# Four of twelve modulation chunks summed earlier in quarters, and the first attention logits issued ahead of two value blocks, in a fused two-network kernel

**Trace summary.** The page is one execution under the profiler, slowest core; times in us unless marked ns, Lnnn a source line. Parts: engine busy times, 40 slices in busy tenths (PEclk is TensorE's granted clock), DMA queues, the critical chain, the costliest instruction groups (busy, mean ns, idle before and its releaser), DMA issues.

```text
span 1653.2 us, 18332 instructions
## 1 busy us (share of the span) xinstructions
PE 1569.5 (95%) x7160; PEld 918.5 (56%) x7160; DVE 896.3 (54%) x1542; ACT 304.2 (18%) x641; POOL 110.2 (7%) x125
## 2 busy tenths in 40 slices
PE   4999999999999999999899899998989979999997
PEld 2445557478888644447665778545855643333332
DVE  1526964858977766855473764567584252111112
ACT  3112114011221200001171212001222312111110
POOL 1000001000000000001000000002131101010101
PEclk9999999999999999999999999999999979999999
DMA  9553432145454655347321899534733349999996
GB/s 334 197 182 124 153 128 103 52 152 201 156 204 157 225 203 191 140 178 266 113 74 60 302 345 327 211 113 157 203 102 128 139 180 380 411 411 410 410 411 244
DMA packets 138982, 350.28 MB, mean 212 GB/s; under 512 B 16025, under 2 KB 16321, under 8 KB 125841
## 3 DMA queue, kind: packets, MB, share of 16 engines
q1 hardware_dynamic: 119808, 315.68, 51.4%
q0 software_dynamic: 18176, 30.27, 5.6%
q10 hardware_dynamic: 912, 3.17, 0.5%
HBM read 371.28 MB, written 15.49 MB: 234 GB/s over the span
## 4 chain that ended last, share of the span: by engine, by line
PE 86%; DMA 7%; DVE 4%; issue 1%; ACT 1%; POOL 0%; SPq 0%; DVEq 0%; ACTq 0%
PE psum L747 72%; PE psum L924 10%; PE psum L751 3%; DMA big<-x_slots 2%; DMA wring<-in_ev_w_in 2%; DMA wring<-in_w_mod 1%; DMA wring<-in_mlp_w 1%; DVE wide L2327 1%; ACT wide L1871 1%; DMA wring<-in_w_ada 1%; DMA wring<-in_w_in 1%; POOL small L1725 0%; DVE big L2831 0%; ACT big L1871 0%; DVE big L3040 0%
## 5 line engine op out<-in xcount | busy, mean ns | idle before, releaser
L747 PE MATMUL psum<-wring,big 128*128 128x512 f32 (+1 forms) x1056 | 360.6, 598 | 6.2 <-issue 4.0
L747 PE MATMUL psum<-wide,wring 128*128 128x256 f32 (+4 forms) x1424 | 300.0, 391 | 2.7 <-DMA wring<-in_w_in 1.9
L747 PE MATMUL psum<-wring,wide 128*128 128x512 f32 (+3 forms) x672 | 260.4, 576 | 8.8 <-DMA wring<-in_w_mod 5.5
L747 PEld LDWEIGHTS psum<-wide,wring 128*128 128x128 f32 (+2 forms) x1424 | 224.0, 185 | 75.3 <-issue 43.1
L747 PEld LDWEIGHTS psum<-wring,big 128*128 128x128 f32 (+1 forms) x1056 | 138.3, 165 | 197.8 <-issue 195.2
L1871 ACT ACTIVATE big<-psum 128x512 f32<-128x512 f32 (+1 forms) x156 | 83.6, 547 | 584.0 <-PE psum L747 402.7
L747 PEld LDWEIGHTS psum<-wring,wide 128*128 128x128 f32 (+1 forms) x672 | 115.1, 186 | 133.4 <-issue 120.5
L2327 DVE SCALAR_TENSOR_TENSOR wide<-wring,csilu,wide 128x512 f32<-128x512 f32 x252 | 176.5, 748 | 3.6
L1871 ACT ACTIVATE wide<-psum 128x256 f32<-128x256 f32 (+2 forms) x119 | 49.0, 425 | 560.6 <-PE psum L747 383.5
L924 PE MATMUL psum<-wide,wring 128*128 128x256 f32 x560 | 123.8, 380 | 0.0
L747 PE MATMUL psum<-big,wide 128*64 128x512 f32 (+2 forms) x472 | 119.5, 570 | 0.0
(11 more groups left out here) (307 smaller groups left out, 1341.2 us busy)
## 6 DMA issues: line engine op xcount, KB each, us to landing
wring<-in_mlp_w SPq DMA_DIRECT2D x40, 2048.0 KB, 9.8
wring<-in_w SPq DMA_DIRECT2D x64, 1024.0 KB, 18.3
wring<-in_w_mod SPq DMA_DIRECT2D x24, 2048.0 KB, 9.1
big<-in_w SPq DMA_DIRECT2D x23, 2048.0 KB, 22.3
wide<-in_w SPq DMA_DIRECT2D x28, 1024.0 KB
wring<-in_w_ada SPq DMA_DIRECT2D x12, 2048.0 KB, 11.8
wring<-in_w_in SPq DMA_DIRECT2D x8, 2048.0 KB, 10.1
wring<-in_ev_w_in SPq DMA_DIRECT2D x6, 2048.0 KB, 12.9
```

The costliest lines, as they stand in the source:

```text
L747: return nc.tensor.matmul(o, a, b, start=first, stop=last)
```

**Old kernel.**

- time, median of three runs: 1654.68 us (1644.96 to 1656.88)
- profiled execution: 1655.01 us, span 1653.2 us
- TensorE matmul busy: 1569.5 us (95%)
- VectorE busy: 896.3 us (54%)
- TensorE's waits from 900 to 1045 us (`up1`): 9.2 us, two times, ended by a weight block's DMA
- TensorE's longest wait from 815 to 900 us (attention): 4.1 us, once, ended by ScalarE
- TensorE busy and VectorE busy, 600 to 620 us (`down0`): 20.00 and 12.58 us of 20
- DMA, 600 to 620 us and 1000 to 1020 us: 210 GB/s and 390 GB/s

**Computes.**

```python
# first network (width 1024): per layer a mixer, then an MLP
def sq_relu_mlp(h, w1, w2):
    return jnp.square(jax.nn.relu(h @ w1)) @ w2      # layer 0: w2 is 4096 x 1024, 512 tokens
...
# layer 1 mixer: grouped attention, 16 query heads, 4 key heads of 64; keys and values of context and x
# with a window on x, rotary embedding, and a sink logit in the softmax's denominator
...
# second network
mod = jax.nn.silu(c) @ w_ada[l] + b_ada[l]           # 1024 -> 6 * 1024: here 12 chunks of 512 columns
sh1, sc1, g1, sh2, sc2, g2 = jnp.split(mod, 6, axis=-1)
h = _rms(x, norm1_g[l]) * (1.0 + sc1[:, None, :]) + sh1[:, None, :]
```

**Patch.** The first four `mod2` blocks leave the ring beside `up1`. They are loaded as sixteen quarters of 512 KB from ScalarE's queue into two buffers, and summed by VectorE in steps 2 to 7, 11 and 12 of `down0`, two quarters a step; TensorE folds each finished chunk after steps 4, 6, 9 and 14 into a PSUM bank of its own. Apart from that, the first pair of attention logits is issued ahead of the values of the two context tiles, the copies of those values move behind the first maxima on VectorE, and the exponentials (`e1`) lie in another region, as the old one is still read by the value products.

```diff
--- before.py
+++ after.py
@@ -123,7 +123,7 @@
 
 BESIDE = {
     "ev_in": _deal([(0, c) for c in range(4, 12)], (1, 1, 1, 2, 1, 1, 1)),
-    "up1": _deal([(2, c) for c in range(12)], (2, 2, 2, 2, 2, 1, 1, 0)),
+    "up1": _deal([(2, c) for c in range(4, 12)], (2, 1, 1, 1, 1, 1, 1, 0)),
 }
 SUMMED = ([m for group in BESIDE["ev_in"] for m in group] + [(1, c) for c in range(12)]
           + [m for group in BESIDE["up1"] for m in group])
@@ -140,6 +140,11 @@
 
 UP_ROWS = {(1, "s4"): 2, (2, "11"): 3, (3, "11"): 4, (3, "s4"): 5, (4, "s1"): 6, (5, "11"): 7, (6, "11"): 8,
            (7, "11"): 9, (7, "s4"): 10}
+
+
+EARLY = 4
+EARLY_QUARTERS = {2: (0, 1), 3: (2, 3), 4: (4, 5), 5: (6, 7), 6: (8, 9), 7: (10, 11), 11: (12, 13), 12: (14, 15)}
+EARLY_ROWS = {4: 0, 6: 1, 9: 2, 14: 3}
 
 
 UP_PRODUCTS = ("11", "12", "s1", "s2", "s4", "s3", "22")
@@ -190,7 +195,7 @@
 
 
 
-ATT_BANKS = (2, 3, 4, 5, 6, 7, 0, 1)
+ATT_BANKS = (4, 5, 6, 7, 0, 1, 2, 3)
 ATT_STEPS = [(gp, i, x) for gp in range(2) for i in range(2) for x in range(2)]
 
 
@@ -295,6 +300,8 @@
         p11, q_sum, e_sum = (region(tmp, 3584 + 512 * a, 512) for a in range(3))
         ps1 = (region(tmp, 0, 512), region(big, 14336, 512))
         up_s = (region(tmp, 0, 4, T), region(tmp, 1024, 4, T), hT[:, 0:4, T:2 * T], region(tmp, 4608, 4, T))
+        early_ring = [region(wide, 2048 + 1024 * a, 2, 512) for a in range(2)]
+        early_sum = region(tmp, 1536, 512)
         up_t1, up_t2 = (region(lnb[:, :, :].rearrange("p a b -> p (a b)"), 1024 * a, 4, T) for a in range(2))
         rows1 = region(big, 0, P)
         rows2 = region(big, P, P)
@@ -339,7 +346,7 @@
         kT = region(big, 4608, 2, 512)
         v1 = region(big, 5632, NT, T)
         rope = region(big, 14336, 2, T)
-        e1 = region(wide[:, :], 0, 4, 2, 512)
+        e1 = region(tmp, 0, 4, 2, 512)
         rope_t = region(big, 10752, 512)
         rates1 = region(big, 11264, 2, T)
         eT1 = region(big, 6656, 2, 2, 2, 512)
@@ -593,6 +600,10 @@
         wt4_used = sem("wt4_used")
         product_full = sem("product_full")
         us_ready = sem("us_ready")
+        early_in = [sem(f"early_in{a}") for a in range(2)]
+        early_used = sem("early_used")
+        early_summed = sem("early_summed")
+        early_done = sem("early_done")
         ut_ready = sem("ut_ready")
         up_full = sem("up_full")
         up_kept = sem("up_kept")
@@ -790,6 +801,15 @@
                         last = mm(o[32 * f:32 * (f + 1), v * P:(v + 1) * P], const[:, at:at + 32],
                                   modsum(n, v)[:, f * P:(f + 1) * P])
                 last.then_inc(bank_full, 1)
+
+            def early_rows(m, o):
+
+                pe.wait_ge(early_summed, m + 1)
+                at = CONST_COLS["row"][0] + 31 - m
+                for f in range(4):
+                    last = nc.tensor.matmul(o[32 * f:32 * (f + 1), 0:P], const[:, at:at + 32], early_sum[:, f * P:(f + 1) * P],
+                                            start=m == 0, stop=m == EARLY - 1, skip_group_check=True)
+                last.then_inc(early_done, 1)
 
             def turn_rows(l, o=None):
 
@@ -1147,6 +1167,10 @@
                     down_step(0, p, s, outs, PRODUCTS)
                     if (p, s) == (0, 1):
                         turn_rows(1, mod_bank)
+                    if step_no(0, p, s) == 3:
+                        early_bank = claim("mod2_early", True)
+                    if step_no(0, p, s) in EARLY_ROWS:
+                        early_rows(EARLY_ROWS[step_no(0, p, s)], early_bank)
             down_step(0, 1, DOWN_STEPS - 1, outs, PRODUCTS[0:5])
             pe.wait_ge(x_ready, 6)
             turn_x("mix1x", xres, (2, 3))
@@ -1203,12 +1227,8 @@
             wait_h("mix1c")
             keys1("k1c", 0)
             rotate("rot11", q_raw[:, 6:8, :], ("q111",))
-            for t in range(2):
-                values_of(t)
-            release(("od_qkv", 2))
-            for b in range(BANKS):
+            for b in ATT_BANKS[0:4]:
                 pe.wait_ge(bank_freed[b], (count[0] - 1 - b) // BANKS + 1)
-            assert all((count[0] + n) % BANKS in ATT_BANKS[0:4] for n in range(2)), count[0] % BANKS
 
             def logits1(s, j):
                 gp, i, x = ATT_STEPS[s]
@@ -1253,15 +1273,26 @@
                                       eT1[:, s % 2, j, e, c * P:(c + 1) * P], c == 0, c == 3)
                 last.then_inc(o_full, 1)
 
+            pe.wait_ge(*moved("k1c"))
+            logits1(0, 0)
+            logits1(0, 1)
+            assert all((count[0] + n) % BANKS in ATT_BANKS[4:8] for n in range(2)), count[0] % BANKS
+            for t in range(2):
+                values_of(t)
+            release(("od_qkv", 2))
+            assert all((count[0] + n) % BANKS in ATT_BANKS[0:4] for n in range(2)), count[0] % BANKS
+            for b in ATT_BANKS[4:8]:
+                pe.wait_ge(bank_freed[b], (count[0] - 1 - b) // BANKS + 1)
+
             S = len(ATT_STEPS)
             for s in range(S + 1):
-                if s < S:
+                if 0 < s < S:
                     logits1(s, 0)
                 if s > 0:
                     turn_e(s - 1, 0)
                 if s > 1:
                     values1(s - 2)
-                if s < S:
+                if 0 < s < S:
                     logits1(s, 1)
                 if s > 0:
                     turn_e(s - 1, 1)
@@ -2085,8 +2116,21 @@
 
                 move(f"q1{p}{b}", q_raw[:, 4 * p + 2 * b:4 * p + 2 * b + 2, :], bank_of(f"q1{p}{b}", 2))
 
+            def load_early(n):
+
+                if n > 1:
+                    act.wait_ge(early_used, n - 1)
+                src = I["w_ada_2"][0][:, (n // 4) * 512:(n // 4 + 1) * 512].rearrange("(k p) n -> p k n", p=P)
+                act.dma_start(early_ring[n % 2], src[:, 2 * (n % 4):2 * (n % 4) + 2]).then_inc(early_in[n % 2], 16)
+
+            act.wait_ge(*up_product("22", 7))
+            for n in range(4 * EARLY - 4):
+                load_early(n)
             keep_products(0, 0)
+            for n in range(4 * EARLY - 4, 4 * EARLY):
+                load_early(n)
             keep_products(0, 1)
+            act.wait_ge(early_used, 4 * EARLY)
             modulate("mix1x")
             move("k1x", k_raw[:, :, :], bank_of("k1x", 2))
             keep_queries(0, 0)
@@ -2119,6 +2163,7 @@
                     act.wait_ge(y_made, s - 1)
                 f(rates1[:, s % 2, :], att_bank(7)[:, 0:T], ACT.Copy).then_inc(rates_kept, 1)
 
+            act.wait_ge(blank_out, 32)
             S = len(ATT_STEPS)
             for s in range(S + 1):
                 if s > 0:
@@ -2342,6 +2387,29 @@
 
                 sum_part((1, m), part * KC // 2, (part + 1) * KC // 2)
 
+            def early_quarter(n):
+
+                m = n // 4
+                dve.wait_ge(early_in[n % 2], 16 * (n // 2 + 1))
+                if n % 4 == 0 and m > 0:
+                    dve.wait_ge(early_done, m)
+                for j in range(2):
+                    k = 2 * (n % 4) + j
+                    w, by = early_ring[n % 2][:, j, :], csilu[:, 16 + k:17 + k]
+                    if k == 0:
+                        step(v_.tensor_scalar(early_sum, w, by, None, ALU.mult))
+                    elif j == 0:
+                        step(v_.scalar_tensor_tensor(early_sum, w, by, early_sum, ALU.mult, ALU.add))
+                    else:
+                        signal(v_.scalar_tensor_tensor(early_sum, w, by, early_sum, ALU.mult, ALU.add), early_used)
+                if n % 4 == 3:
+                    dve.sem_inc(early_summed, 1)
+
+            def add_early_rows():
+
+                dve.wait_ge(early_done, EARLY)
+                free(v_.tensor_copy(modrows[:, :], bank("mod2_early")[:, 0:P]), "mod2_early")
+
             def add_row(chunk):
 
                 l, m = chunk
@@ -2351,7 +2419,7 @@
                 n = SUMMED.index(chunk)
                 if n > 0:
                     dve.wait_ge(rows_added, n)
-                if chunk == next(x for x in SUMMED if x[0] == l):
+                if l < 2 and chunk == next(x for x in SUMMED if x[0] == l):
                     ins = v_.tensor_copy(rows, src)
                 else:
                     ins = v_.tensor_tensor(rows, rows, src, ALU.add)
@@ -2856,8 +2924,14 @@
             for n in range(2):
                 sums_of_step(n)
             finish_mod(1, 0, 12)
+            def early_of_step(n):
+
+                for q in EARLY_QUARTERS.get(n, ()):
+                    early_quarter(q)
+
             for n in range(2, DOWN_STEPS):
                 sums_of_step(n)
+                early_of_step(n)
             n = DOWN_STEPS
             first_left(0, 0)
             weight_sums_begin(n)
@@ -2875,6 +2949,8 @@
             layer_norm(1, (3,))
             for n in range(DOWN_STEPS + 3, 2 * DOWN_STEPS):
                 sums_of_step(n, n < 2 * DOWN_STEPS - 1)
+                early_of_step(n)
+            add_early_rows()
             first_left(0, 1)
             first_right_begin(0, 1)
```

(5 more changed lines are left out.)

**Forecast.** TensorE was taken to bound the kernel almost everywhere, the DMA during layer 1's first MLP matrix. The terms summed as 1654.7 - 12.8 - 7 + 1.5 = 1636 us, with 1627 to 1649 us eight times in ten.

**After the run.** New time over old: 0.992, so faster.

The changed kernel takes 1637.43 us, the median of six runs (1634.07 to 1643.68), against 1649.82 us for the kernel before in six runs (1644.96 to 1656.88): a ratio of 0.992, 95% interval 0.9893 to 0.9947. It is faster by 0.8%.

The account below looks back on a forecast made before the run.

Parts of the forecast that it names:

- The relief of the DMA in that matrix: Layer 1's first MLP matrix: taking four blocks out saves 8.3 us of idle and 4.5 us of clock, 12.8 us.
- The start of attention: Start of attention: two value blocks fill TensorE's wait for maxima and exponentials; 7 us saved, 2.3 us of it for clock.
- The moved sums: Layer 0's second matrix: 24 us more VectorE work mostly fits its waits; waiting for TensorE's fold is charged 1.5 us.
- The strongest way to a slower kernel: Layer 0's second matrix: late weight sums stall TensorE in eight steps, 40 us; 1675 us; slower by over 1% 0.06.
- the most likely class it gave: Whole kernel: faster by over 1%, chance 0.66, against 0.28 for within 1% and 0.06 for slower by over 1%.

**Why the time came out close although terms of the sum were off.**

The main cause of the measured gain is that TensorE no longer waits for weight blocks while layer 1's first MLP matrix runs. With only the four modulation chunks moved, and attention as before, those waits (9.2 us, two times) were gone, the stretch from that matrix to the end of the MLP fell from 228.6 to 212.3 us, and the kernel took 1642.78 us against 1652.51 us. The main loss is that the sums moved into the second matrix of layer 0 make that matrix 8.3 us longer.

**The relief of the DMA in that matrix: right in mechanism, somewhat small in size.** The prediction held that three 2 MB blocks a unit of TensorE's work were too many at 387 GB/s, and counted 8.3 us of idle and 4.5 us of half clock. With the same blocks loaded but four of them summed in two operations instead of eight, the waits stayed at 9.0 us and the time at 1652.65 us against 1652.51 us, so it was the bytes, not VectorE's hold on the slots. The stretch fell by 16.3 us. Waits are 9.2 us of it: the prediction read 4.15 us of the first wait, as the rows it used begin at 940 us, and 0.93 us of that wait lay just before. About 2.2 us are TensorE's folds of the four chunks (short products that add a chunk up over the partitions), which only moved to the earlier matrix: with two accumulators in turn for the moved sums, and no new waits, that matrix is 2.2 us longer than before. The prediction counted the folds in neither place, and they cancel. The remaining 4.9 us are the two stretches of half clock. They began while TensorE was idle and reached into the work behind: in the kernel before TensorE worked 4.15 us at a granted clock of 0.50 from 941.5 to 948.3 us and 5.69 us from 979.0 to 985.8 us, work that takes 4.9 us less at full clock. After the change the clock is 1.00 in the windows at 940 to 948 us and 976 to 984 us. The Trainium skill, "TensorE: Matmul & The Clock Gate", Part 1, has the clock at 1.2 GHz after idleness and at 2.4 GHz after sustained work; the trace agrees with the two levels (0.50 and 1.00) and with a fall in the gaps of 5.1 and 4.1 us.

The four blocks went to ScalarE's queue as well as to an earlier place; that the gain comes from the place and not from the queue is argued, not shown, as no run moved them to the other queue alone. In the second matrix of layer 0, where they now are loaded, the engines moved 183 GB/s on average before the change and 218 GB/s after it, so there was room. The Trainium skill, "DMA: Bandwidth & Descriptors", section "Issuing engines are not separate DMA queues", says that transfers asked for by different engines run on the same 16 DMA engines and interleave. No run here shows that.

**The start of attention: right in mechanism, too large by 2 us.** The prediction counted 7 us for the wait for maxima and exponentials and the half clock behind it. With the attention part alone the stretch fell by 5.3 us (152.7 to 147.4 us), and in the whole change by 5.0 us. The 4.1 us wait and the half clock did go. What was left out of the sum are the new short waits: 0.9 us for the copy of a context value block out of its PSUM bank, which now stands behind the first maxima on VectorE, and 1.0 us for the copy of the first turned tile.

**The moved sums: this step failed.** The prediction saw that the one accumulator makes VectorE wait until TensorE has folded the chunk before, but charged 1.5 us, as it looked at the weight sums of the very next step alone. VectorE waited 4.9 us for the fold of the second chunk, began the weight sums of the last step of the first pass late, added two more quarters (3 us), and came late to the turn of the two passes, where it also has to take five finished products out of PSUM (the drains) and add them to x. Its first drain there began 1.0 us behind TensorE's first product of the second pass; before the change it began 8.3 us ahead of it, and with two accumulators 6.0 us ahead. At the turn TensorE waited 3.1, 0.7 and 1.3 us, and that step took 18.0 us instead of 12.0 us; 5.1 us of the difference are idle in the trace, and where the other 0.9 us went is not shown. VectorE's longer wait of 9.3 us, for the fold of the first chunk in the middle of the pass, cost next to nothing: the step behind it took 12.18 us, and 12.12 us with two accumulators. With two accumulators in turn, and every operation otherwise the same, these waits vanished, the step took 12.0 us, and the matrix took 191.6 us instead of 197.7 us: the charge is 6.1 us. Side by side on one chip this kernel took 1634.73 us against 1639.84 us. The other 2.2 us of the 8.3 us are the folds.

**The strongest way to a slower kernel** that the prediction named, a stall of 3 us in every step with quarters and the loss of the clock, did not come. TensorE's waits came at the turn of the passes only. The granted clock stayed at 1.00 there in the changed kernel; with the chunks moved and attention as before it fell to 0.50 for 3.4 us there, and the matrix took 197.74 us all the same.

**The sum, and the base.** The prediction's terms give -18.3 us for the change; the three stretches it touches give -12.9 us (+8.3 for the second matrix of layer 0, -5.0 for attention, -16.3 for the MLP of layer 1). The medians, 1649.82 and 1637.43 us, give -12.4 us. That the predicted 1636 us came within 1.4 us of the measured time is luck: the terms promised 5.9 us too much, and the base of 1654.68 us, the median of three runs, was 4.9 us above the median of six, 1649.82 us. From 1649.82 us the same terms would have given 1631.5 us. So the forecast of the time held while the most likely class it gave, faster by over 1%, did not: the gain is 0.8%, and its interval reaches just past 1%.

What stays open is the 2.5 us by which the stretch behind the MLP of layer 1 was shorter after the change. Nothing was altered in it. It took 525.9 us in the kernel before and in the one with short sums, and 522.5 to 523.4 us in all the others, the one with the attention part alone among them; its granted clock was 0.97 after and 0.96 before. It is not counted for the change.

**What to carry to other kernels.**

A block taken out of a stretch that is bound by its transfers can give back more than the wait: here 9.2 us of waits came with 4.9 us lost to half clock behind them. When the work is moved to where an engine has spare time, count not its busy time but the place in that engine's order: a wait for another engine in front of sums that are due later is carried along to the tightest point, here the turn of two passes, and a second buffer removed it here at no cost in work. Compare stretches between marks of the same work, since whole runs of one kernel can differ by more than the change: twelve runs of the kernel before lay between 1644.1 and 1659.01 us.

**What the runs showed of the hardware that was not expected.**

The first 550 us hold the same work in all kernels here, and they took between 551.15 and 558.47 us in eight profiles. In the shortest TensorE worked 3.3 us of it at a granted clock of 0.50, in the longest 23.4 us. The second matrix of layer 0 repeated within 0.02 us wherever its program was the same, attention and the MLP of layer 1 within 0.5 us. The mean granted clock of the whole span lay between 0.975 and 0.988 in these profiles.

The same short waits brought the clock down in one profile and not in others. At the turn of the passes TensorE waited 3.1 us and then 0.7 to 1.3 us once or twice. In both profiles of the changed kernel the granted clock stayed at 1.00 there: from 650 to 670 us in the first of them TensorE was busy 2.80, 3.70, 3.67 and 4.70 us of each 5 us. In the profile with the chunks moved and attention as before it was 0.50 for 3.4 us from the end of the 3.1 us wait on. Single waits of 4.1 us for a block and for ScalarE in the kernel before were both followed by 0.50.
